# Six projections of a mixer in three products instead of one, and the modulation weights streamed earlier

### What does this kernel compute?

```python
def first_block(x, c, ...):
    mod = jax.nn.silu(c) @ w_ada[l] + b_ada[l]              # 1024 x 6144
    sh1, sc1, gt1, sh2, sc2, gt2 = jnp.split(mod, 6, axis=-1)
    h = modulate(rmsnorm(x, g_norm1[l]), sh1, sc1)
    y = hybrid_mixer(h, w_in[l], ...)
    x = x + gt1[:, None, :] * y
    ...                                                      # 32 experts
def hybrid_mixer(h, w_in, ...):
    z = h @ w_in                                             # 1024 x 5128
    glu_a, glu_b, q, k, v, o, i_pre, f_pre, g_a, g_b = jnp.split(z, offs, axis=-1)
    u = glu_a * jax.nn.sigmoid(glu_b)
    u = causal_dwconv(u, conv_dw_w, conv_dw_b)               # 31 taps
    u = jax.nn.silu(layernorm(u, conv_ln_g, conv_ln_b))
    y_a = u @ w_conv_out
    qk = jax.nn.silu(causal_dwconv(jnp.concatenate([q, k], axis=-1), qk_conv_w, qk_conv_b))   # 4 taps
    ...
    hm = mlstm_chunkwise(heads(q), heads(k), heads(v), i_g, f_g)
    hm = hm * jax.nn.sigmoid(heads(o))                       # after a norm of each head
    y_b = hm.reshape(B, S, M_INNER) @ w_m_out
    merged = jax.nn.sigmoid(g_a) * y_a + jax.nn.sigmoid(g_b) * y_b
    return merged @ w_out
```

### What was edited?

- The plan puts 3, 4, 4, 3, 1, 1 modulation items behind the first six projections (before: 2 behind each of the first eight), and each of `w_in4` to `w_in9` takes a second slot for its high part.
- `w_in4` to `w_in9` go through `split_products`. ScalarE makes their high parts (`cast_in`), VectorE their low parts (`low_half`, two per weight), and once also the high and low parts of the activations `hT`.
- VectorE's order: low halves now stand between groups of the 31 taps.
- The sigmoid of ga goes to two rows of `mod` instead of `h`, whose memory holds the high part of the activations; the load of modulation row 2 into `mod` is issued once the two branches are merged. `hlo` lies over `hT`.

```diff
@@ -55,7 +55,7 @@
 def stream_plan():
 
 
-    after = [2, 2, 2, 2, 2, 2, 2, 2, 0, 0]
+    after = [3, 4, 4, 3, 1, 1, 0, 0, 0, 0]
     assert 4 + sum(after) == 20
     plan = {"ada0": 0}
     plan.update({f"ada_item{n}": n for n in range(4)})
@@ -63,6 +63,9 @@
     for j in range(10):
         plan[f"w_in{j}"] = g
         g += 1
+        if j >= 4:
+            plan[f"high_in{j}"] = g
+            g += 1
         for _ in range(after[j]):
             plan[f"ada_item{n}"] = g
             n += 1
@@ -219,7 +222,7 @@
         uhi = mixr[:, CC * UP:CC * (UP + S)].rearrange("p (a b) -> p a b", b=S)
         mhi = mixr[:, CC * (UP + S):CC * (UP + 2 * S)].rearrange("p (a b) -> p a b", b=S)
         mlo = mixr[:, CC * (UP + 2 * S):CC * (UP + 2 * S + QP)].rearrange("p (a b) -> p a b", b=QP)[:, :, 0:S]
-        sga = h
+        sga = mod[:, 0:3:2, :]
         sgb = mod[:, 3:5, :]
         so = mod[:, 5, :].rearrange("p (t n) -> p t n", t=TT)
 
@@ -382,7 +385,7 @@
             eng.wait_ge({"act": ht_act, "dve": ht_dve}[who], n)
 
         turned_rows = {0: 2, 1: 4, 2: 5, 3: 6, 4: 8, 5: 15, 6: 24, 7: 37, 8: 51}
-        ROWS_AFTER = {3: 1, 5: 2, 7: 3}
+        ROWS_AFTER = {2: 1, 4: 2, 7: 3}
         HALF_NORMS = {1: 0, 4: 1, 5: 2, 6: 3, 7: 4}
         squares_before = {0: 0, 1: 2, 2: 6, 4: 10, 5: 14, 6: 18, 7: 22}
         roots_before = {2: 0, 4: 4, 5: 6, 6: 8, 7: 10}
@@ -394,7 +397,7 @@
             return ring[:, g % NS, 2048 * (n % 2):2048 * (n % 2) + 2048].rearrange("p (c n) -> p c n", n=512)
 
         HIGH_SLOTS = [g for name, g in plan.items() if name.startswith("high")]
-        SPLIT = ["conv_out", "m_out", "w_out0", "w_out1"]
+        SPLIT = [f"w_in{j}" for j in range(4, 10)] + ["conv_out", "m_out", "w_out0", "w_out1"]
 
         def parts_of(name, n, kc=KC):
 
@@ -746,8 +749,6 @@
                 store_rows(g)
                 if g + 2 < 5:
                     load_bias(g + 2)
-                if g == 1:
-                    load_mod(0, 2)
                 if g == 2:
                     for z, src in enumerate((mod_dram[0, 3, :], mod_dram[0, 4, :], a["g_norm2"][0, :])):
                         if z == 0:
@@ -763,6 +764,7 @@
             pool.dma_start(rbias[:, NG:36], a["b_re"].broadcast_to([P, NE])).then_inc(wr_in, 16)
 
             pool.wait_ge(merged, 1)
+            load_mod(0, 2)
             load_mod(0, 5)
             wait_x(pool, 1)
             load_gain(2)
@@ -1078,20 +1080,27 @@
 
             names = ["glu_a", "glu_b", "q", "k", "v", "o", "ga", "ga", "gb", "gb"]
 
+            def x_ready_(hf, t, k, y):
+                if k == 0:
+                    pe.wait_ge((lhs_high, lhs_low)[y], 1)
+
             def w_in(j, u, g, norm=None):
 
                 if j < 4:
                     by_weights(names[j], u, g, norm)
                 else:
-                    by_tokens(names[j], u if j < 6 else 2 * (j % 2) + u, u, hT, slot(g, KC, 512), KC)
+                    split_products(f"w_in{j}", [(names[j], u if j < 6 else 2 * (j % 2) + u)], [u], hhi, hlo, ready=x_ready_,
+                                   last_use=(u == 1))
 
             n = 4
             for j in range(8):
                 g = plan[f"w_in{j}"]
-                wait_item(pe, g)
+                if j < 4:
+                    wait_item(pe, g)
                 for u in range(2):
                     w_in(j, u, g, 0 if j == u == 0 else None)
-                owed[0] += 1
+                if j < 4:
+                    owed[0] += 1
                 if j == 0:
                     gates()
                 if j == 1:
@@ -1149,31 +1158,25 @@
 
             scores(0)
             scores(1)
-            g = plan["w_in8"]
-            wait_item(pe, g)
-            w_in(8, 0, g)
+            w_in(8, 0, None)
             channel_sum("lnvar", usq_ready, 1, cacc)
             numerator(0)
             scores(2)
-            w_in(8, 1, g)
-            owed[0] += 1
+            w_in(8, 1, None)
             numerator(1)
             scores(3)
-            g = plan["w_in9"]
-            wait_item(pe, g)
-            w_in(9, 0, g)
+            w_in(9, 0, None)
             numerator(2)
-            w_in(9, 1, g)
-            owed[0] += 1
+            w_in(9, 1, None)
             numerator(3)
             turn_rows(4)
 
 
             def u_ready_(hf, t, k, y):
-                pe.wait_ge((lhs_high, lhs_low)[y], 1)
+                pe.wait_ge((lhs_high, lhs_low)[y], 2)
 
             def hm_ready_(hf, t, k, y):
-                pe.wait_ge((lhs_high, lhs_low)[y], 2 + t)
+                pe.wait_ge((lhs_high, lhs_low)[y], 3 + t)
 
             for t in range(TT):
                 for n in range(2):
...
@@ -1671,6 +1674,10 @@
 
             rows_turned(0)
             modulate(0)
+            act.wait_ge(nt_full, 4)
+            act.wait_ge(ht_dve, 4)
+            act.wait_ge(ht_act, 4)
+            act.copy(hhi[:, :, :], hT[:, :, :]).then_inc(lhs_high, 1)
             empty(lambda b: act.copy(col[:, :, :], b[:, 0:CC * 45].rearrange("p (c n) -> p c n", c=CC)))
 
 
@@ -1682,6 +1689,9 @@
             for j in range(2):
                 take("glu_b", j, cacc[:, 2 * j:2 * j + 2, :], two, ACT.Sigmoid)
             for name, pad in (("q", qpad), ("k", kpad)):
+                if name == "k":
+                    rows_turned(1)
+                    cast_in("w_in4")
                 for j in range(2):
                     if name == "q" and j == 0:
                         act.wait_ge(consts, 1)
@@ -1689,19 +1699,21 @@
             for c in range(CC):
                 act.wait_ge(qk_conv, c + 1)
                 act.activation(qpad[:, c, 0:S], cacc[:, c, :], ACT.Silu).then_inc(qk_silu, 1)
-            rows_turned(1)
+            cast_in("w_in5")
             for t in range(TT):
                 take("v", t, vm[:, t, :, 0:P], chunks)
             for c in range(CC):
                 act.wait_ge(qk_conv, CC + c + 1)
                 act.activation(kpad[:, c, 0:S], cacc[:, c, :], ACT.Silu).then_inc(qk_silu, 1)
+            rows_turned(2)
+            cast_in("w_in6")
             for t in range(TT):
                 take("o", t, so[:, t, :], whole, ACT.Sigmoid)
-            rows_turned(2)
+            cast_in("w_in7")
+            cast_in("w_in8")
             for j in range(4):
                 take("ga", j, sga[:, j % 2, (j // 2) * 512:(j // 2 + 1) * 512], whole, ACT.Sigmoid)
             rows_turned(3)
-            cast_in("conv_out", kc=CC)
 
             def gb(j):
                 take("gb", j, sgb[:, j % 2, (j // 2) * 512:(j // 2 + 1) * 512], whole, ACT.Sigmoid)
@@ -1722,11 +1734,13 @@
             empty(columns)
             gate_exp(0)
             gate_exp(1)
+            cast_in("w_in9")
             gb(0)
             filled(act, "lnvar", 0)
             act.activation(ln[:, 1, :], bank_of("lnvar", 0)[:, 0:S], ACT.Sqrt, bias=eps5[:, 0:1], scale=1.0 / DC)\
                .then_inc(g_free["act"], 1)
             gate_exp(2)
+            cast_in("conv_out", kc=CC)
             gb(1)
             cast_in("m_out", kc=CC)
             gate_exp(3)
@@ -2138,15 +2152,28 @@
             glu()
             add_rows(1)
             u_taps(0, 7)
+            add_rows(2)
             q_conv(0)
-            u_taps(7, 12)
+            u_taps(7, 10)
+            for hf in range(2):
+                low_half("w_in4", hf)
+            filled(dve, "k", 1)
+            dve.wait_ge(lhs_high, 1)
+            dve.tensor_tensor(hlo[:, :, :], hT[:, :, :], hhi[:, :, :].bitcast(F32), ALU.subtract).then_inc(lhs_low, 1)
             q_conv(1)
-            u_taps(12, 16)
-            add_rows(2)
-            u_taps(16, 22)
+            for hf in range(2):
+                low_half("w_in5", hf)
             add_rows(3)
-            u_taps(22, CONV_W)
+            u_taps(10, 19)
+            for hf in range(2):
+                low_half("w_in6", hf)
+            u_taps(19, 28)
+            for hf in range(2):
+                low_half("w_in7", hf)
             add_rows(4)
+            u_taps(28, CONV_W)
+            for hf in range(2):
+                low_half("w_in8", hf)
 
 
             filled(dve, "lnsum", 0)
@@ -2191,9 +2218,9 @@
             exponents(1)
             weigh(0)
             weigh(1)
-            low_half("conv_out", 0, CC)
+            low_half("w_in9", 0)
             finish(0)
-            low_half("conv_out", 1, CC)
+            low_half("w_in9", 1)
             exponents(2)
             read(dve, "lnvar", 0)
             step(dve.reciprocal(ln[:, 0, :], ln[:, 1, :]))
@@ -2201,12 +2228,14 @@
             dve.wait_ge(ud_ready, 1)
             dve.tensor_tensor(uacc[:, :, :], uacc[:, :, :], bc(ln[:, 0:1, :], [P, CC, S]), ALU.mult).then_inc(un_ready, 1)
             weigh(2)
+            low_half("conv_out", 0, CC)
             finish(1)
+            low_half("conv_out", 1, CC)
             exponents(3)
             weigh(3)
             finish(2)
             low_half("m_out", 0, CC)
-            dve.wait_ge(lhs_high, 1)
+            dve.wait_ge(lhs_high, 2)
```

(8 more changed lines are left out.)

### What did one profiled run look like?

One profiled execution on the slowest core, in us unless ns is written; L12 is line 12 of the kernel. 1 busy time (PEld: TensorE's weight loads), 2 busy tenths in 40 slices (PEclk: granted clock), 3 DMA queues, 4 the chain that ended last, 5 costly groups with the idle time before them and its releaser, 6 DMA issues.

```text
span 1468.4 us, 19620 instructions
## 1 busy us (share of the span) xinstructions
PE 1338.4 (91%) x8039; PEld 942.0 (64%) x8039; DVE 621.8 (42%) x1008; ACT 409.5 (28%) x598; POOL 169.0 (12%) x212
## 2 busy tenths in 40 slices
PE   4999998899998898889886998899999898999997
PEld 1773356666454444444442785689999766799997
DVE  1176456451111111111113545765555665565555
ACT  1101072312000000000002536543333535443333
POOL 2000001103131123112310100000000030000000
PEclk8999999979999999999998999999999999999999
DMA  9989932878999999999999647635555665245530
GB/s 374 400 347 360 343 115 62 326 294 343 425 426 426 427 425 428 426 426 426 427 425 395 209 172 287 223 108 173 192 198 204 215 215 173 86 170 202 173 114 29
DMA packets 110967, 410.65 MB, mean 280 GB/s; under 512 B 5800, under 2 KB 50985, under 8 KB 85310
## 3 DMA queue, kind: packets, MB, share of 16 engines
q1 hardware_dynamic: 106800, 403.72, 70.5%
q0 software_dynamic: 2288, 4.93, 1.2%
q10 hardware_dynamic: 1822, 1.21, 0.3%
HBM read 408.72 MB, written 1.12 MB: 279 GB/s over the span
## 4 chain that ended last, share of the span: by engine, by line
PE 62%; DMA 24%; DVE 7%; ACT 3%; issue 3%; POOL 1%; SPq 0%; DVEq 0%; ACTq 0%; POOLq 0%
DMA ring<-in_w_e_up 22%; PE bank L1462 16%; PE bank L979 9%; PE bank L1503 8%; PE bank L1249 6%; PE bank L1026 6%; PE bank L1017 4%; PE bank L931 3%; DMA ring<-in_w_in 2%; PE bank L1283 2%; PE bank L1261 1%; PE bank L1235 1%; PE bank L957 1%; ACT hT L1637 1%; PE bank L1477 1%
## 5 line engine op out<-in xcount | busy, mean ns | idle before, releaser
L1249 PE MATMUL bank<-ring,hT 128*64 128x256 f32 x2048 | 231.5, 382 | 25.0 <-DMA ring<-in_w_e_up 15.3
L1249 PEld LDWEIGHTS bank<-ring,hT 128*64 128x64 f32 x2048 | 145.4, 137 | 102.1 <-DMA ring<-in_w_e_up 24.5
L2630 DVE TENSOR_TENSOR ring_low<-ring,w_high_part 128x2048 fp32r<-128x2048 f32 x66 | 150.9, 2292 | 76.4 <-ACT w_high_part L1910 75.2
L1462 PE MATMUL bank<-h_high,w_high_part 128*128 128x256 f32 x640 | 181.2, 283 | 1.5 <-DVE ring_low L2630 1.5
L1462 PE MATMUL bank<-h_high,ring_low 128*128 128x256 f32 x640 | 181.1, 283 | 0.0
L1462 PE MATMUL bank<-h_low,w_high_part 128*128 128x256 f32 x640 | 181.1, 283 | 0.0
L1910 ACT CAST w_high_part<-ring 128x2048 fp32r<-128x2048 f32 x64 | 121.3, 1902 | 59.1 <-PE bank L1503 59.1
L1283 PE MATMUL bank<-ring,phase 128*64 128x512 f32 x512 | 119.7, 610 | 19.8 <-DMA ring<-in_w_e_down 16.6
L1787 ACT ACTIVATE phase<-bank 128x256 f32<-128x256 f32 x32 | 12.3, 383 | 402.5 <-PE bank L1249 402.5
L1462 PEld LDWEIGHTS bank<-h_high,w_high_part 128*128 128x128 f32 x640 | 122.8, 192 | 2.6 <-DVE ring_low L2630 1.9
L1462 PEld LDWEIGHTS bank<-h_low,w_high_part 128*128 128x128 f32 x640 | 122.8, 192 | 0.7
(11 more groups left out here) (413 smaller groups left out, 1909.3 us busy)
## 6 DMA issues: line engine op xcount, KB each, us to landing
ring<-in_w_e_gate SPq DMA_DIRECT2D x32, 2048.0 KB, 24.2
ring<-in_w_e_up SPq DMA_DIRECT2D x32, 2048.0 KB, 23.3
ring<-in_w_e_down SPq DMA_DIRECT2D x32, 2048.0 KB, 23.2
ring<-in_ada_w SPq DMA_DIRECT2D x24, 2048.0 KB, 9.8
ring<-in_f_w_in SPq DMA_DIRECT2D x44, 1024.0 KB, 7.6
ring<-in_w_ada SPq DMA_DIRECT2D x12, 2048.0 KB, 17.2
ring<-in_f_w_out SPq DMA_DIRECT2D x22, 1024.0 KB, 6.1
ring<-in_w_in SPq DMA_DIRECT2D x10, 2048.0 KB, 8.6
```

The lines of the kernel that those rows point to most:

```text
L1249: last = pe.matmul(sc[0][64 * n:64 * n + 64, m * 256:(m + 1) * 256], xw[:, b % 2, k, :], s[:, k, n * 256:(n + 1) * 256], start=(k == 0), s ...
L1462: last = pe.matmul(sc[m][:, u * S:(u + 1) * S], w[z][:, k, u, :], (hhi, hlo)[y][:, k, :], start=(k == 0 and z == y), stop=(k == KC - 1 and ...
L2630: dve.tensor_tensor(unit(kind, g, ring_low), unit(kind, g), hi.bitcast(F32), ALU.subtract).then_inc(w_low, 1)
```

### How fast was the old version?

| | |
|---|---|
| time, median of 3 runs | 1470.67 us (1466.44 to 1472.07) |
| profiled execution | 1470.33 us, span 1468.4 us |
| TensorE busy, share of the span | 1338.4 us, 91% |
| VectorE busy | 621.8 us, 42% |
| ScalarE busy | 409.5 us, 28% |
| mean granted TensorE clock | 0.973 of full speed |
| data moved | 410.65 MB, mean 280 GB/s |
| TensorE busy from 60 to 210 us | 150.00 of 150 us |
| VectorE busy from 60 to 180 us | 67.28 of 120 us |
| the expert stage from 360 to 900 us | DMA share 0.94, 390 GB/s |

### What happened to the run time?

The edit cost 1.0% of the run time.

The changed kernel took 1484.10 us (median of 4 runs, 1481.58 to 1486.17) against 1469.22 for the kernel before (4 runs): a ratio of 1.010, 95% interval 1.0072 to 1.0128, or 14.9 us slower. Its profiled execution has a span of 1483.2 us against 1468.4.

A forecast was written before the change was run, and what follows sets the result against it. The prediction expected late `w_in4` weights and then VectorE's order, not TensorE, to bound the first block's mixer projections. Channel sum +14 us, last two projections -4, gave +10 us: 1480 us, range 1466 to 1492.

The forecast's parts named there:

- Step 1: First block's mixer projections: six split ones take 10.9 us each instead of 13.92, saving about 18 us of TensorE.
- Step 2: Weight stream: `w_in4`'s weights, 18th 2 MB item behind those of `w_in0` at 5.3 us each, land near 131 us.
- Step 3: VectorE's order puts 61 us ahead of the channel sum; TensorE waits some 14 us and the sum slips by about 14.
- Step 4: Last two projections: give back 6 us at most, less 2 for two more low halves between VectorE's heads, so 4.
- The other side of the forecast: Modulation items at 4.7 us, weights near 120, channel sum slips 3, end near 1463 us; faster by over 0.5%: 0.14.

### Why was the prediction right in direction and a third short in size?

The forecast was a kernel some 10 us slower, most likely 1480 us; it took 1484.1 against 1469.2, 14.9 slower.

**The main cause.** The change splits six of the ten projection weights into a high part, which ScalarE makes, and a low part, which VectorE subtracts in two halves. It asked one in-order engine, VectorE, to make twelve more low halves, and put those of the third and the fourth split projection behind nine and eighteen of the convolution's 31 taps, which VectorE also runs, while it left VectorE idle for 18.8 us until the first of these weights came. The fourth split projection then waited 7.67 us, and TensorE's channel sum, which the tokens' part of the mixer follows, started at 195.8 us instead of 183.6. Moving ten taps into that idle time, so that fewer stood ahead of the later low halves, and nothing else, took the kernel from 1484.1 to 1472.5 us, 11.6 less, and brought the channel sum to 184.1. The second cause is ScalarE's order: it waited 8.2 us for the weights of the memory branch's output product (`m_out`) with the fourth head's exponential behind it. Moving that cast and its low half later, alone, gave 1476.7 us, 7.4 less by 4 runs; on top of the moved taps it gave 6.1 less, by 10 runs each. Both together gave 1466.35, 17.8 less than the changed kernel and 0.15% (interval 0.01% to 0.28%) below the kernel before.

**Step 1, the gain on TensorE: 18 us for six projections, 3.0 each.** Right within 10%: an undisturbed split projection took 11.1 us against 13.9, 2.8 less. Per product with 512 columns that is 0.87 us plain (13.92 us for 16 of them) and 3 x 0.227 split (2.72 us for twelve). The Trainium skill, page "FP8 and Floating Point Precision", section "TensorE Precision Notes", lists true FP32 as four passes through the array; the trace agrees, since a quarter of 0.87 us is 0.217 us, near the 0.227 of one product of the split.

**Step 2, the weights of the fifth projection land near 131 us.** They were there at 126.8. The term was mis-sized by 4 us: the stream ran at 416 GB/s from 60 to 90 us. The forecast had taken the 376 of the kernel before at its DMA share of 95%, which is 396 at full; but there the share fell to 0.57 and 0.66 from 72 to 78 us, until TensorE freed slots of the ring. That the kernel's fifth projection would be held by this is right: TensorE reached it at 125.8 and started it at 131.2, after cast and subtraction. With the stream order and the earlier row sum alone, all projections plain, the same point was passed at 127.6 without a wait, the channel sum was 3.7 us late and the kernel took 4.9 us more.

**Step 3, VectorE's order makes the taps and the low halves late, and the channel sum slips by 14.** Right in mechanism and nearly in size: 12.3. The forecast's 61 us from the first low half to the last tap ran as 60.4 (128.76 to 189.2). It put 14 us of waiting in front of the seventh and eighth projection; the trace has 8.8 of idle time there and, at the fifth, 6.0 that weren't counted one by one. It left out one term altogether: behind each long wait TensorE ran at a granted clock of 0.50, which made the fifth projection 15.6 us long and the eighth 13.6, 3.9 and 2.5 us more than undisturbed. That the sum came out close is partly luck, as two errors offset each other. The eighth projection started at 181.9 us, 6 before the forecast's 188, since its weights' parts were 4 us early and the first half is enough to begin; and it then ran 2.5 us longer than undisturbed. The 3.9 us at the fifth cost the channel sum nothing, for VectorE's queue set the start of the eighth.

**Step 4, the last two projections give back 6 us less 2 for VectorE's extra halves, 4 in all. This step failed.** From the channel sum to the last head's numerator they gave 1.2 us, and up to the start of the first output product (`conv_out`) the stretch even grew, from 40.3 us to 43.9, where the forecast had it shrink by 4. That is 7.6 us of error; less the 1.7 us by which the channel sum was less late than forecast, and 1.0 that the later stages gave back, it leaves the 5 us by which the total was short. The forecast looked at VectorE's extra halves there and not at the ring. Each split weight now holds two of six slots, so the load of `m_out` had to wait for the ninth projection and was issued at 218.5 us instead of 182.4 (with the new stream order but all projections plain it was issued at 174.3, so it is the double slots that delay it). ScalarE stood at its cast from 219.6 to 227.8, and the exponential, three activation table loads (1.28 us each), the normed convolution's `uT` and the emptying of the bank that `conv_out` waited for came behind it. With the cast moved later, this stretch took 34.8 us against 40.3 before, 5.5 less: the forecast's 4 and more.

**The other side of the forecast**, an end near 1463 us by modulation items so fast that the weights land near 120 us, didn't come about: they landed at 126.8, and the taps still stood in front of the low halves. What a landing at 120 would have given wasn't run.

**What stays open.** With both orders mended TensorE does some 17 us less work up to `conv_out` and starts it 6.7 us earlier. The trace of that kernel places the rest: 2.9 us idle ahead of the fourth projection, 3.5 and 0.7 at the fifth, and 1.7 and 1.8 in slow matmuls behind these waits. Whether another stream order with the split products would win them back wasn't tried. Of the lead of 6.7 us, 4.4 are left by the second group of `w_out0` (261.25 us against 265.67): its first group took 5.59 us against 3.87, at a granted clock of 0.70 from 254 to 260 us where the kernel before had 1.00 for its own (260 to 265 us). In the span 4.3 are left. The medians of the times differ by 2.3 only; the profiled run of the kernel before took 1470.3 us, 1.6 more than the median beside this kernel.

### What carries over to other kernels?

A product made cheaper by preparing its operands on another engine is worth what that engine's program order leaves of it: write down, for each prepared part, when its input lands and what stands in front of it in the queue, and put long, free-floating work (the taps) into the idle time before the landing, not behind it. When a weight takes two slots of a ring instead of one, follow every later load to the use that frees its slot, and see who waits for it in order and what waits behind. And when one part of a change is to be run alone, take along the small moves that were made for it: the stream order without its row sum cost 20.6 us, with it 4.9.

### What did the hardware show that was not expected?

TensorE can run slow behind a wait. After 5.4 and 7.7 us without work it was granted 0.50 of its clock (1.2 GHz) from 132 to 137 and from 182 to 187 us, and the first eight products took 3.75 us instead of 1.98; in all the two projections were 3.9 and 2.5 us longer. Only the second of these made the kernel later, as the first fell ahead of a wait for VectorE. Under steady matmuls the clock came back to 1.00 (147 to 160 us). The Trainium skill, page "TensorE: Matmul & The Clock Gate", section "What's actually happening", names exactly these two clocks and says that activity releases the throttle; the trace agrees, with 0.50 behind the waits and 1.00 under steady work. The length of a wait alone doesn't tell whether the clock falls. Ahead of the fourth projection 2.67 us of idle time made it 15.5 us long (stream order and row sum moved, all projections plain; granted clock 0.50 from 106 to 109 us), and 2.93 and 2.94 us made it 15.8 in two kernels with split projections. But 3.19 us with the stream order alone left it at 14.1 us and the clock at 1.00, as did 2.32 us in the changed kernel.
